# A branch product cut by columns: most of it between the last attention heads, the rest at the end

## The edit

The product is cut by columns. Columns 32 to 512, whose `oT` is complete once the fourth tile has been turned, are made for one block of features at each of the heads 34 to 39, and for the two blocks that remain directly behind head 39 (`early_branch`). They go to one PSUM bank, `TB[:, 1]`, and VectorE gates them in place in `sgb` (`early_gated`); each next block waits until the one before is gated. The 80 other columns, 0 to 32 and 512 to 560, are made at the old place (`late_branch`) and gated there in two small operations, and what follows is as before. The two buffers `gated0` and `gated1` go.

```diff
-    gated = [nc.alloc_sbuf_tensor_at(f"gated{i}", [P, T], F32, offset=TAILS + T * 4 * i) for i in range(2)]
...
+    EARLY_ROWS, AT_EARLY = 4, {34 + n: n for n in range(KM)}
...
+    def late_columns():
+
+        return [(0, NS), (EARLY_ROWS * P, T)]
...
+        def early_branch(n):
+
+            if n == 0:
+                at = block_at["yb"]
+                pe.wait_ge(w_loaded[at % 2], loads_at[at])
+                pe.wait_ge(S["oT_done"], EARLY_ROWS)
+                pe.wait_ge(S["grp_ptd"], 2)
+            else:
+                pe.wait_ge(S["yb_gated"], n)
+            w = weights(("yb", n), KC, D_MODEL)
+            for j in range(KC):
+                last = pe.matmul(TB[:, 1, 0:EARLY_ROWS * P - NS], w[:, j, n * P:(n + 1) * P], oT[:, j, NS:EARLY_ROWS * P], start=(j == 0), stop=(j == KC - 1))
+            last.then_inc(S["yb_early"], 1)
+
+        def late_branch(n):
+
+            out, w = begin(("yb", n)), weights(("yb", n), KC, D_MODEL)
+            for i, (a, b) in enumerate(late_columns()):
+                for j in range(KC):
+                    last = pe.matmul(out[:, i, 0:b - a], w[:, j, n * P:(n + 1) * P], oT[:, j, a:b], start=(j == 0), stop=(j == KC - 1))
+            last.then_inc(g_ready, 1)
...
             if first:
                 turn_probs(a + 1)
+            if a in AT_EARLY:
+                early_branch(AT_EARLY[a])
...
         turn_out(NT - 1)
+        for a in range(ATTEND, max(AT_EARLY) + 1):
+            early_branch(AT_EARLY[a])
         pe.wait_ge(S["ov_done"], 2)
         pe.wait_ge(S["oT_done"], NT)
...
         for n in range(KM):
-            transposed(("yb", n), KC, D_MODEL, n * P, oT)
+            late_branch(n)
+        pe.wait_ge(S["yb_gated"], KM)
...
+        def early_gated(n):
+
+            dve.wait_ge(S["yb_early"], n + 1)
+            freed(dve, ("gb", n))
+            x = sgb[:, n, NS:EARLY_ROWS * P]
+            step(dve.tensor_tensor(x, TB[:, 1, 0:EARLY_ROWS * P - NS], x, ALU.mult), S["yb_gated"], free=True)
...
             if a in AT_KEYS:
                 key_product(AT_KEYS[a])
+            if a in AT_EARLY:
+                early_gated(AT_EARLY[a])
...
         at_out(NT - 1)
+        for a in range(ATTEND, max(AT_EARLY) + 1):
+            early_gated(AT_EARLY[a])
...
-            x = gated[n % 2]
-            step(dve.tensor_tensor(halved(x[:, :]), src[:, :, 0:HALF], halved(sgb[:, n, :]), ALU.mult), free)
+            x = sgb[:, n, :]
+            for i, (a, b) in enumerate(late_columns()):
+                step(dve.tensor_tensor(x[:, a:b], src[:, i, 0:b - a], x[:, a:b], ALU.mult), free if i else None, free=not i)
```

More of the change, by code:

```diff
@@ L487, in build_in @@
         relpad_done prompt_mask newhot_loaded w_high w_split tile_val tile_high hw_high hw_split dn_half
-        relpad_loaded dve_tap dec_done win_ready kw_loaded cleared compare_made compare_counted ki_stored y_last y_row4""".split()
+        relpad_loaded dve_tap dec_done win_ready kw_loaded cleared compare_made compare_counted ki_stored y_last y_row4 yb_early yb_gated""".split()
     S = {n: sem(n) for n in names}
```

## What the kernel has to compute

```python
o = attend(q, k, v, qi, ki, wi)                      # 8 heads of 64
y_b = o.reshape(b, t, D_ATTN) @ w_b_out              # (t, 512) @ (512, 1024)
x = x + (jax.nn.sigmoid(ga) * y_a + jax.nn.sigmoid(gb) * y_b) @ w_o
xn2 = rms_norm(x, g_ffn)
...
```

## Baseline

| what | value |
| --- | --- |
| time, median of 3 runs | 1221.85 us (1219.01 to 1224.35) |
| profiled execution, its own time | 1213.35 us |
| profiled execution, span of the trace | 1211.5 us |
| TensorE (PE) busy | 1104.3 us, 91% of the span |
| VectorE (DVE) busy | 774.3 us, 64% |
| ScalarE (ACT) busy | 310.0 us, 26% |
| GpSimd (POOL) busy | 177.4 us, 15% |
| mean granted TensorE clock | 0.949 |

### Profiler output for the unedited kernel

How to read it: one execution, slowest core, us unless ns; L and a number is a source line. 1 busy time by engine, 2 the same in 40 slices (tenths; PEclk the granted TensorE clock), 3 DMA queues, 4 the chain that set the end, 5 groups by cost and what they waited for, 6 DMA issues and landing times.

```text
span 1211.5 us, 16823 instructions
## 1 busy us (share of the span) xinstructions
PE 1104.3 (91%) x6738; PEld 893.0 (74%) x6738; DVE 774.3 (64%) x1577; ACT 310.0 (26%) x633; POOL 177.4 (15%) x187
## 2 busy tenths in 40 slices
PE   5999899999779998977756899999999999999996
PEld 3667797764557743435434479999999999999996
DVE  5297997788879999887731154495767565642211
ACT  2111243121201134421313223432323121232220
POOL 0011210000011223145674300000000000001011
PEclk9999999999889999985977889999999999999999
DMA  9110640204143555246667333123232323133331
GB/s 310 47 69 2 221 150 1 70 1 141 69 172 123 147 174 174 81 140 194 218 198 249 100 81 105 36 71 104 71 105 70 105 70 105 48 96 91 94 103 35
DMA packets 109607, 134.49 MB, mean 111 GB/s; under 512 B 8081, under 2 KB 76588, under 8 KB 108484
## 3 DMA queue, kind: packets, MB, share of 16 engines
q1 hardware_dynamic: 90997, 76.67, 20.9%
q0 software_dynamic: 13184, 45.42, 12.1%
q10 hardware_dynamic: 5349, 11.34, 2.7%
HBM read 127.89 MB, written 5.51 MB: 110 GB/s over the span
## 4 chain that ended last, share of the span: by engine, by line
PE 69%; DVE 18%; issue 4%; ACT 4%; another core or an unknown queue 2%; POOL 1%; DMA 1%; ACTq 0%; DVEq 0%
PE G L1300 12%; PE G L1301 12%; PE G L1302 12%; PE G L1013 7%; PE G L798 7%; PE G L778 6%; DVE odd_taps L1525 2%; ACT late L2285 2%; DVE hT L1525 2%; DVE junk L1619 2%; PE TB L1141 2%; PE TB L1037 1%; DVE ksel L1835 1%; PE UB L1236 1%
## 5 line engine op out<-in xcount | busy, mean ns | idle before, releaser
L1300 PE MATMUL G<-xnH,whi 128*128 128x274 f32 x704 | 205.2, 291 | 1.1 <-DVE aext L1992 0.8
L1301 PE MATMUL G<-xnL,whi 128*128 128x274 f32 x704 | 203.5, 289 | 0.0
L1302 PE MATMUL G<-xnH,wlo 128*128 128x274 f32 x704 | 202.9, 288 | 0.0
L1013 PE MATMUL G<-xnT,wring 128*128 128x280 f32 x512 | 137.3, 422 | 10.3 <-ACT nats L2224 5.0
L1300 PEld LDWEIGHTS G<-xnH,whi 128*128 128x128 f32 x704 | 132.4, 188 | 1.8 <-issue 1.0
L1301 PEld LDWEIGHTS G<-xnL,whi 128*128 128x128 f32 x704 | 133.4, 189 | 0.0
L1302 PEld LDWEIGHTS G<-xnH,wlo 128*128 128x128 f32 x704 | 133.1, 189 | 0.0
L1923 DVE TENSOR_TENSOR wlo<-wraw,whi 128x2048 fp32r<-128x2048 f32 (+1 forms) x38 | 76.4, 2011 | 86.2 <-ACT whi L2454 85.5
L1013 PEld LDWEIGHTS G<-xnT,wring 128*128 128x128 f32 x512 | 98.1, 198 | 39.6 <-issue 6.7
L2594 POOL DMA_INDIRECT ksel<-in_cache_k_dram,gather_row x64 | 69.2, 1081 | 335.2 <-DVE gather_row L1787 176.3
L1300 PE MATMUL G<-hfH,whi 128*128 128x274 f32 x352 | 102.6, 292 | 0.0
(11 more groups left out here) (423 smaller groups left out, 2074.6 us busy)
## 6 DMA issues: line engine op xcount, KB each, us to landing
wraw<-in_w_up_dram SPq DMA_DIRECT2D x44, 512.0 KB, 5.0
wring<-in_w_in_dram SPq DMA_DIRECT2D x8, 2048.0 KB
wraw<-in_w_down_dram SPq DMA_DIRECT2D x16, 704.0 KB, 4.4
qB<-scr_q SPq DMA_DIRECT2D x32, 256.0 KB
wring<-in_w_in_dram ACTq DMA_DIRECT2D x3, 2048.0 KB
wring<-in_w_o_dram SPq DMA_DIRECT2D x2, 2048.0 KB
toep<-scr_toep SPq DMA_DIRECT2D x1, 2432.0 KB, 15.0
wqi<-in_w_in_dram SPq DMA_DIRECT2D x2, 1024.0 KB, 9.8
```

What stands on the lines that cost most here:

```text
L1013: last = pe.matmul(out[:, i, 0:b - a], w[:, j, c:c + P], x[:, j, a:b], start=(j == 0), stop=(j == depth - 1))
L1300: pe.matmul(out, w_hi, x_hi, start=start, stop=False)
L1301: pe.matmul(out, w_hi, x_lo, start=False, stop=False)
L1302: return pe.matmul(out, w_lo, x_hi, start=False, stop=stop)
```

## Forecast, written ahead of the run

TensorE was taken to bound the stretch: +9.5 us of products and about 2 us of waits, less small gaps, gave about +10; VectorE +3 and clock 1 to 3 made about +14, so 1236 us, range 1228 to 1244.

## Measured

Change in run time: +1.6%.

The changed kernel took 1240.95 us (median of 10 runs, 1234.21 to 1245.25) against 1221.49 us before (median of 10 runs, 1217.49 to 1225.79): 19.5 us more, ratio 1.016, 95% interval 1.0136 to 1.0184. It is slower by 1.6%, clear of the noise.

A forecast was written before the change was run, and what follows sets the result against it.

The forecast's parts named there:

- Hardly any free time to fill: TensorE around the last heads: little idle time to fill, about 1.35 us before head 35 and half a microsecond at the end.
- TensorE's extra work, +9.5 us: Branch products on TensorE: early parts 25.9 us plus late parts 16.2 us make 42.1 us against 32.55, or +9.5 us.
- New waits, about 2 us: Decode group's masking and single early PSUM bank each wait for a gating of some 0.7 us, about 2 us with handing over.
- VectorE as the last engine at the end, +3 us: Late blocks: VectorE needs 19.4 us against TensorE's 16.2, and the output projection needs the last block, about +3 us.
- The clock, 1 to 3 us: TensorE's clock may fall around the new waits, as at 703 to 705 us before, costing another 1 to 3 us.
- The sum: Whole kernel: nothing behind the change has slack, so the terms add up to about +14 us.
- The strongest objection: Whole kernel not slower, about 1225 us, if clock stays full, short matmuls are cheap, VectorE's chain hides; same 0.10, faster 0.03.

## Looking back

### Why the prediction was right, and where its reasons were wrong

The main cause of the slower kernel is twofold, each half about 10 us. Cutting a branch product of 560 columns into 480 (an early block) and 32 + 48 (a late block) makes it dearer for TensorE: made at the old place with nothing moved, the cut products took 42.55 us in place of 32.55, and the kernel 9.9 us more than before (ratio 1.0102). And collecting all the late blocks into one row at the end lets TensorE's clock fall to half: with the same products in an order in which long and short alternate, the kernel took 9.7 us more than before, against 19.5 us as changed. Some 2 us of that difference may be two new waits that this order avoids too. With ScalarE's and VectorE's weight splits moved ahead of the row, so that nothing in it waits, the row still took 22.9 us, where eight late blocks at full clock take 13.8.

The forecast time was near and its range held, but only one of the two halves was forecast at about its size. The range held in part by luck: 3 us for VectorE that did not come stood in for part of a loss of about 12 us at half clock.

- **Hardly any free time to fill: right.** The prediction held that TensorE has little idle time between the last heads, 1.35 us ahead of head 35 and half a microsecond at the end. The wait ahead of head 35 was 1.8 us (the 1.35 us were the part of it after 687 us), and it and about 0.5 us behind head 39 were filled; the eight early blocks cost 27 us at the full clock.
- **TensorE's extra work, +9.5 us: near, by two errors that offset.** The cut alone measured +10.0 us in the trace and +9.9 us in the time. The price of a short product, forecast at 0.126 us from a group of 16-column products, was 0.108 us at full clock (1.73 us for 16), so the late parts were set 2.4 us too high (16.2 us against 13.8). The forecast also set new products at full clock against the old 32.55 us, of which 2.4 us are the half clock at its start (eight blocks of 3.77 us are 30.2); that loss did not go away. It showed at the seventh early block, 5.84 us against 3.42. In the Trainium skill, the page "TensorE: Matmul & The Clock Gate", section "LDWEIGHTS (loading the stationary operand)", gives a weight load a price by the weight's columns alone, by which 128 columns come to 107 ns as an estimate; the trace agrees at full clock, where 32 and 48 columns went by in 0.108 us an instruction, and not at half clock, where they took 0.213 us. Merging the two pieces into one product of 96 columns cost 0.110 us an instruction, with half as many of them.
- **New waits, about 2 us: right.** TensorE waited 1.35 us for the decode group's masking, which VectorE began only after a gating, and 0.75 us for another gating ahead of the last early block.
- **VectorE as the last engine at the end, +3 us: this step failed.** The prediction set VectorE's 19.4 us for the late stage against 16.2 us of TensorE. As changed, VectorE waits 1.6 us in each of the last late blocks for TensorE, so TensorE, at half clock, is the last. With VectorE's two weight subtractions taken out of that stage the kernel still took 20.6 us more than before (ratio 1.0153). The waits that VectorE and ScalarE do cause at the start of the stage cost under 1 us (23.6 us with them), since TensorE needs 22.9 us for the late blocks without any wait. VectorE and ScalarE set the pace only when the late products were halved in number; then the stage took 17.7 us and the kernel 1231.83 us.
- **The clock, 1 to 3 us: mis-sized, and for another reason.** The prediction put the fall down to the new waits, and its sum took the lowest value, 1 us. The costly fall came with the row of short products: with the weight splits moved ahead, so that nothing waits in the row, TensorE was busy for 16.00 of 16.00 us at a granted clock of 0.50, and a late block took 3.41 us in place of 1.73. By the traces the late stage of the changed kernel is 23.6 us against 13.8 us (8 x 1.73) at full clock, +9.8 us, and the start of the output projection behind it 7.8 us against 5.4 us, +2.4 us. A fall around the new waits did come, at the seventh early block, but its 2.4 us only stand in for those at the start of the old product. The same page of the Trainium skill, section "Why this matters for your kernels", puts a drop of the clock down to idle gaps between bursts of matmuls; this trace shows one without a gap, and here the measurement decides.
- **The sum.** From the end of head 34's logits to the second turn of the residual: cut +11.0 (8 x (3.42 + 1.73 - 3.77)), late stage +9.8, projection's start +2.4, waits +2.1, filled gaps -2.3: 23.0 us against 23.1 us in the traces. The forecast of +14 us had the cut nearly right and lacked most of the clock; the measured +19.5 us lies in the range given. The traces are of one execution each, and that of before, at 1213.35 us, was 8 us quicker than the median; why the difference in this stretch is 3.6 us larger than that of the medians stays open.
- **The strongest objection did not come.** The prediction allowed for about 1225 us if the early products keep the clock up, the short matmuls are cheaper than 0.126 us and VectorE's chain hides. The early products do keep the clock up through the heads (0.98), and short matmuls were somewhat cheaper, but only at full clock, which they did not keep. Even in the alternating order, where they kept it nearly throughout, the kernel took 1231.49 us: the cut alone costs about 10 us.

What exactly in the row of short products lets the clock fall was not tried further; shown is that it falls in a row of them without a wait and stays up when long products stand between.

### What to carry to other kernels

Price a cut of a matmul by its weight loads: a piece of 32 columns with a full 128 x 128 weight cost 0.108 us here and one of 96 columns 0.110 us, nearly half of what 280 columns cost (0.236 us), so a thin rest must be rare or merged before work is moved forward into gaps. Look at the granted clock beside the busy share: here TensorE read as 100% busy at half its clock, and thin products mixed with wide ones kept the clock that the same products lost when collected in a row. Before moving work off a bound engine's long stage, count the idle time at the new place; here it was 2.3 us for 27 us of work.

### What the runs showed of the hardware

- TensorE's granted clock fell from 1.00 to 0.50 while it was busy without a gap, with 32- and 48-column products of 32-bit data behind full weight loads (128 of them in 22.9 us); with a 480-column block ahead of each 16 it stayed at 1.00 for 25 us.
- At full clock an instruction of 96 columns with such weights took 0.110 us, one of 32 or 48 columns 0.108 us.
- These short products slow down with the clock as well: 16 took 1.73 us at 1.00 and 3.41 us at 0.50.
